# The sample's tile moved from the ninth place of the retention stage to the first

**Profiler page.** How to read it: one execution, slowest core, us unless ns; L and a number is a source line. 1 busy time by engine, 2 the same in 40 slices (tenths; PEclk the granted TensorE clock), 3 DMA queues, 4 the chain that set the end, 5 groups by cost and what they waited for, 6 DMA issues and landing times.

```text
span 888.4 us, 13739 instructions; the slowest of 8 cores (884.0 to 888.4 us)
## 1 busy us (share of the span) xinstructions
PE 815.2 (92%) x4936; PEld 427.8 (48%) x4936; DVE 365.3 (41%) x545; ACT 249.8 (28%) x469; POOL 216.6 (24%) x256
## 2 busy tenths in 40 slices
PE   2899977889889898979999999999999999999996
PEld 1754433444445444435555555555555544444443
DVE  2455435567676687864222212221222122222222
ACT  3577422343432434333111111111111111111111
POOL 3253324353554667542000000000000000000000
PEclk9999999999999999999999999999999999999999
DMA  9959707012111274211755546362222003323311
GB/s 207 229 143 195 156 1 122 25 66 77 61 72 49 79 143 138 93 71 66 167 71 72 80 63 87 57 95 31 42 41 32 1 1 119 119 95 119 118 60 60
DMA packets 23138, 78.25 MB, mean 88 GB/s; under 512 B 2640, under 2 KB 4432, under 8 KB 22304
## 3 DMA queue, kind: packets, MB, share of 16 engines
q0 software_dynamic: 7664, 27.92, 21.4%
q1 hardware_dynamic: 15120, 49.37, 16.3%
q10 hardware_dynamic: 288, 0.08, 0.0%
HBM read 85.68 MB, written 19.60 MB: 119 GB/s over the span
## 4 chain that ended last, share of the span: by engine, by line
PE 74%; ACT 6%; DVE 6%; issue 6%; POOL 5%; DMA 1%; DVEq 0%; ACTq 0%; POOLq 0%; SPq 0%
PE pb L884 18%; PE pb L840 18%; PE pb L844 18%; PE pb L635 6%; PE pb L644 5%; PE pb L751 4%; POOL sb_wd L464 2%; ACT sb_wd L1001 2%; DVE sb_wd L1062 1%; ACT sb_xs L952 1%; DMA sb_X<-xp 1%; POOL sb_ht L502 1%; POOL sb_wd L525 1%; ACT sb_wd L991 1%; PE pb L769 1%
## 5 line engine op out<-in xcount | busy, mean ns | idle before, releaser
L840 PE MATMUL pb<-sb_xt,sb_gu 128*128 128x422 bf16 (+1 forms) x880 | 176.8, 344 | 3.0 <-DVE sb_wd L1242 3.0
L844 PE MATMUL pb<-sb_xt,sb_gu 128*128 128x422 bf16 (+1 forms) x880 | 175.9, 343 | 0.0
L1250 DVE TENSOR_TENSOR sb_ht<-pb,sb_sgate 128x422 bf16<-128x422 f32 (+1 forms) x110 | 65.9, 599 | 249.6 <-PE pb L844 249.6
L884 PE MATMUL pb<-sb_wd,sb_ht 128*128 128x512 bf16 (+1 forms) x748 | 161.7, 379 | 0.0
L644 PE MATMUL pb<-sb_ht,sb_xt 128*128 128x512 bf16 (+2 forms) x560 | 130.5, 387 | 0.2 <-DVE sb_X L1191 0.2
L1009 ACT ACTIVATE sb_sgate<-pb 128x422 f32<-128x422 f32 (+1 forms) x110 | 57.6, 523 | 248.5 <-PE pb L840 248.4
L840 PEld LDWEIGHTS pb<-sb_xt,sb_gu 128*128 128x128 bf16 x880 | 85.6, 97 | 75.3 <-issue 4.1
L844 PEld LDWEIGHTS pb<-sb_xt,sb_gu 128*128 128x128 bf16 x880 | 85.7, 97 | 72.7 <-issue 0.8
L884 PEld LDWEIGHTS pb<-sb_wd,sb_ht 128*128 128x128 bf16 (+1 forms) x748 | 73.6, 99 | 87.9 <-issue 0.4
L635 PE MATMUL pb<-sb_xt,sb_wd 128*128 128x512 bf16 (+2 forms) x576 | 94.3, 324 | 12.8 <-DVE sb_ht L1140 7.0
L644 PEld LDWEIGHTS pb<-sb_ht,sb_xt 128*128 128x128 bf16 (+2 forms) x560 | 54.2, 100 | 61.4 <-issue 5.0
(11 more groups left out here) (107 smaller groups left out, 727.4 us busy)
## 6 DMA issues: line engine op xcount, KB each, us to landing
sb_X<-xp SPq DMA_DIRECT2D x32, 512.0 KB, 5.3
yp<-sb_X SPq DMA_DIRECT2D x32, 512.0 KB, 2.8
sb_gu<-gub POOLq DMA_DIRECT2D x22, 512.0 KB, 6.1
sb_X<-yp SPq DMA_DIRECT2D x16, 512.0 KB, 3.8
sb_wd<-wdb POOLq DMA_DIRECT2D x11, 512.0 KB, 9.3
sb_ht<-wretb POOLq DMA_DIRECT2D x4, 1024.0 KB, 23.2
sb_wd<-cwb POOLq DMA_DIRECT2D x3, 768.0 KB, 15.8
sb_wd<-srT SPq DMA_DIRECT2D x8, 256.0 KB, 3.0
```

The lines of the kernel that those rows point to most:

```text
L840: ins = e.matmul(PB[bg][:, :c1 - c0], lhsT=GU[:, f % 3, kc, 0:128], rhs=XT[:, kc, 16 + c0:16 + c1], start=(kc == 0), stop=(kc == 7))
L844: ins = e.matmul(PB[bu][:, :c1 - c0], lhsT=GU[:, f % 3, kc, 128:256], rhs=XT[:, kc, 16 + c0:16 + c1], start=(kc == 0), stop=(kc == 7))
L884: ins = e.matmul(PB[bk][:n, :], lhsT=HT[:, f, mcol(t):mcol(t) + n], rhs=WD[:, f, cb * 512:(cb + 1) * 512], start=(f == 0), stop=(f == NFF ...
L1250: e.tensor_tensor(out=HT[:, f, c0:c1], in0=PB[gu_banks(k)[1]][:, :c1 - c0], in1=sgate[:, k % 2, :c1 - c0], op=ALU.mult).then_inc(S["dve_ht ...
```

**Starting point.**

| | us |
|---|---|
| median of 3 runs (890.78, 891.5, 932.12) | 891.5 |
| the profiled execution | 890.23 |
| its span on core 1, the slowest | 888.4 |
| its spans on cores 0 to 7 | 888.2, 888.4, 884.5, 884.9, 886.5, 884.0, 887.1, 885.6 |
| stage 2 on core 1, from the first score products to the first FFN product | 145.6 to 392.8 |

**Computes.**

```python
xn = _rmsnorm(x, norm1_g); z = xn @ w_in                 # b_gate, c_gate, h, q, k, v, g
u = c_gate * h
conv_out = b_gate * sum(w_conv[j] * ext[:, j:j + L] for j in range(3))
# retention, chunk by chunk: S is the state of 8 heads, 64 x 64 each
scores = einsum('nihd,njhd->nhij', q, k) * decay
o = einsum('nhij,njhe->nihe', scores, v) + einsum('nihd,nhde->nihe', q * q_decay, S)
S_new = exp(L * log_gamma) * S + einsum('njhd,njhe->nhde', k * k_decay, v)
ret_out = silu(g) * groupnorm(o)
x = x + concatenate([conv_out, ret_out]) @ w_out
xn = _rmsnorm(x, norm2_g)
x = x + (silu(xn @ w_gate) * (xn @ w_up)) @ w_down
```

**Modification.** The list of places is written in another order, and two lines follow from it. `SIDX` becomes 1, the prompt tiles 1 to 8 move one place back, tiles 9 to 16 keep places 10 to 17, and every engine's own steps for the sample move with `SIDX`: the masked queries from item 9 to item 1, the 64 matmuls from item 10 to item 2, the eight state updates from items 10 to 17 to items 2 to 9, the first FFN loads from item 12 to item 4. SP's loop starts one turn earlier, since the first updated state is ready before any residual. The third edit keeps a wait from asking for more than 8 updates.

```diff
--- before.py
+++ after.py
@@ -24,7 +24,7 @@
 XCOLS = 2128
 MCOLS = 2112
 
-ORDER = [0] + list(range(1, 9)) + [SAMPLE] + list(range(9, 17))
+ORDER = [0, SAMPLE] + list(range(1, 17))
 SIDX = ORDER.index(SAMPLE)
 NORD = len(ORDER)
 
@@ -387,9 +387,10 @@
             e.dma_start(out=ncT, in_=cso[:, :, :].rearrange("p c n -> p (c n)")).then_inc(S["o_nc"], 16)
             load_s0(0)
             load_s0(1)
-            for i in range(4, NORD + 3):
-                store_x1(i - 3)
-                if i + 1 < NORD:
+            for i in range(3, NORD + 3):
+                if i >= 4:
+                    store_x1(i - 3)
+                if 4 <= i < NORD - 1:
                     x1_stored(w, i - 3)
                     w.wait_ge("act_xs2", i - 3)
                     load_x(L_RES + i, x_rows(ORDER[i + 1]), rows(ORDER[i + 1]))
@@ -713,7 +714,7 @@
                 pq = pbf(4)
                 w.wait_ge("pool_q", i)
                 w.wait_ge("act_QK", i - 1)
-                w.wait_ge("dve_s0t", i - SIDX - 1)
+                w.wait_ge("dve_s0t", min(8, i - SIDX - 1))
                 if i == SIDX:
                     for h in range(8):
                         ins = e.transpose(out=pq[:, h * 64:h * 64 + n],
```

**After the run.** Change in run time: -0.67%.

The changed kernel takes 885.5 us (median of 4 runs, 884.8 to 887.4) against 892.3 us before (median of 4; three of them are those shown above). The ratio is 0.9933, 95% interval 0.9908 to 0.9958: faster by some 6 us, within 2%. The profiled execution took 887.35 us. A second measurement on another chip gave 0.9953, interval 0.9923 to 0.9984; the two intervals overlap.

The account below looks back on a forecast made before the run. PE was taken as busy in the FFN stages, so only the retention stage could change: 890.2 - 2.4 (full clock) - 0.7 (slow stretches) = 887.1, median 1.3 above, said 888.5 us; forecast case 886.5 to 890.5, range 885 to 892.5.

Parts of the forecast that it names:

- The end: Last scores to first FFN product: 2.75 us instead of 6.35, as the last item becomes plain; -3.6 us.
- Rival 2: Another wait, such as masks or busy ACT, replaces line 1242 before the first FFN product; 890.3 us, chance 0.14.
- Entry: Item 1: the sample's wider q sum on POOL is no longer hidden by slack; +1.0 us.
- Distance 1 to 2: Scores of item 1 to item 2: 14.65 us against 11.02, DVE's masked queries ending after POOL's; +3.6 us.
- Distance 2 to 3: Scores of item 2 to item 3: PE waits for the first key mask; +2.0 us on 12.3.
- The window: Distances 3 to 10, with key masks and state updates: 3.8 us extra at full clock, against 3.2 before.
- Half clock: Stretches at 1.2 instead of 2.4 GHz: 7.5 us against 8.2 (front 4.3, two of 1.6 later, end none); -0.7 us.
- Rival 3: Slow stretches vanish as items 11 to 17 become plain: 3.3 us against 8.2, 884.2 us; chance 0.14.
- No instruction comes or goes: Whole change: the instruction count stays the same and all costs are of place.
- Rival 1: More slow-clock stretches than before, PE being emptier in the first three items: 11.4 us against 8.2, 892.3 us; chance 0.2.

Follow-up runs that it names:

- place8: Kernel before with the sample's tile at place 8 instead of 9 and the decay behind the loop left out: ratio 0.9955, -3.8 us on undisturbed cores.
- p9_early_update: Kernel before with the last state update in item 17 moved right behind the score masks: ratio 0.9970, -1.9 us on undisturbed cores.
- p1_end_wait: Changed kernel with a wait for ScalarE's squares put ahead of the first FFN product: ratio 0.9967 to the kernel before, -1.5 us on undisturbed cores.
- p1_dve_masks: Changed kernel with both halves of the sample's masked queries on VectorE, none on GpSimd: ratio 0.9877 to the kernel before, -5.7 us on undisturbed cores.
- p1_fill: Changed kernel with repeated value products and seven unread projections on TensorE at the front: ratio 0.9893 to the kernel before, -5.5 us on undisturbed cores.

**Why the prediction was right, and where it was not.**

The direction held, and so did the place of the gain and the sizes at full clock; the term for half clock did not. By its steps:

- **The end, -3.6 us**: 2.75 us after the last scores, as forecast, on each core. `place8` and `p9_early_update` show it from the kernel before, `p1_end_wait` from the changed one. Rival 2 is out in the changed kernel: the masks, next in line, show in `place8`, where a decay runs beside line 1180 (0.3 us), and no run of the changed kernel has them.
- **Entry, +1.0**: the q sum takes 2.38 us for 1.30, and the mean core reaches the first scores 1.1 us later. Single cores scatter by some 4 us there, so the 1.1 confirms the size only roughly.
- **Distance 1 to 2, 14.65**: 14.61, with the rows in the order given. The value rested on DVE's half ending after POOL's, and it ended 1.08 us after it; `p1_dve_masks` shows that POOL's half is what held it up. The rule of the Trainium skill, page "SBUF — State Buffer", section "SBUF: two separate sides", that the two engines lock each other out for a whole instruction, agrees with these rows (3.92 us beside POOL's 4.05, 1.21 alone).
- **Distance 2 to 3, 14.3 at full clock**: 13.98 at full clock, in `p1_fill`, with PE at the projection 3.31 us after the scores where I had said 3.35. In the changed kernel itself no core shows full clock there, and the distance is 15.6.
- **The window**: distances 14.94, 14.68, 15.07, 15.04, 15.03, 15.33 and 15.03 at full clock, 105.1 us together (the 15.04, distance 6 to 7, from `p1_end_wait`, since no core of the changed kernel shows it); plain, the same seven are 14.0 and six of 14.45, 100.7, so 4.4 us above them, forecast 3.8. Seven of 14.45 follow, but on four of the eight cores the first of them, 10 to 11, has a half-clock stretch (16.13).
- At full clock that is +1.1, +0.5 (234.9 for 234.4) and -3.6, together -2.0; forecast +1.0, +0.2 and -3.6, -2.4.
- **Half clock, -0.7**: this term was mis-sized. Averaged over the cores, slow stretches cost 7.1 us before (front 3.2, the rest between the scores 3.4, end 0.5) and 4.8 after (1.6, 3.1, 0), -2.3. I had sized it on core 1 alone, where the front had lost 1.7, and let it rise to 4.3. On the other cores it already lost more: 2.7 us in distance 1 to 2 on half of them, 1.6 in 2 to 3 on seven of eight. After the change every core has the 1.6 in 2 to 3 and none the 2.7, since the half-clock time of distance 1 to 2 falls into PE's waiting. Of the 3.1 after the front, 2.2 lie in the window, where I had put 3.2, and 0.8 in the item behind it, where I had put none. Rival 3, which let stretches go, was half true.
- **"No instruction comes or goes"** was wrong by one decay of 1.04 us, without cost.
- **The time**: forecast 3.0 us below the median of before, measured 6.0; the 885.5 lies just inside the range that ended at 885. Of the 3.0 between, 1.3 is in the mean core (-4.3: 1.6 more from half clock, 0.4 less at full clock, and rounding), and 1.7 I put down to the scatter of the slowest core, which is not shown: the other measurement of the same two kernels gave 0.9953, 4.2 us.
- **Luck**: the profiled execution took 887.35 us where the sum said 887.1 for it, but core 1, on which I had done the sum, got there by two misses that cancel. It reached the first scores 2.1 us later (forecast 1.0), and its distances together grew by 0.2 us (forecast 1.2: 0.2 at full clock and 1.0 of half clock). Its end is 5.4 us shorter, forecast 5.3.

Rival 1 is out in the form given: stretches did not reach the 11 us (6.2 on the worst core), though idle PE can bring them on, as `p1_fill` and `p1_end_wait` show from two sides.

Not tried: the entry's 1.1 us (a narrower q sum for the sample). Open: why the distance 6 to 7 has a stretch on all eight cores of the changed kernel.

**What to carry to other kernels.**

Work with side effects on later items (here eight state updates behind one tile) should end well before the pipeline's last item: its final wait is not hidden by a next item, and one place earlier was enough for most of the gain. Two engines that hold each other up, as DVE and POOL did here (3.92 us for 1.21), are not two engines for one short job; try both halves on the faster one. A short idle of TensorE can cost twice, once as itself and once as a half-clock stretch behind it, and a few products that nobody reads can be cheaper, here as long as they ran while the clock was still up.

**What the runs showed of the hardware.**

In many executions on two chips some cores ran at a granted clock of 0.81 from 134 us to about 295 us, and an item took 16.3 us where it took 15.0. It came in pairs of neighbours (0 and 1, 2 and 3, 4 and 5, 6 and 7): in each of the 166 executions of the experiments both cores of a pair had a mean granted clock below 0.975, or neither. In the profile of the changed kernel's second measurement these are cores 0 and 1 and cores 4 and 5, one pair on each die, without the other cores of the same die; in that of `place8` both pairs of one die. Core 0 and core 2 of the former profile, the stretch from 200 to 290 us (columns as in the earlier trace rows):

```profile
200.00:290.00 90.00, 86.80 (x539) 42.66 (x537) 65.68 (x95) 33.55 (x65) 54.50 (x46) 0.81 0.36 110
```

```profile
200.00:290.00 90.00, 77.83 (x561) 41.02 (x572) 67.46 (x97) 36.21 (x71) 54.30 (x45) 0.96 0.35 114
```

PE is busy for 86.8 us there against 77.8, of 90; an instruction of VectorE, ScalarE or GpSimd takes about the same time on both (0.69, 0.51 to 0.52 and 1.2 us on average). Such cores ended 7 to 12 us later (889.7 and 891.4 us against 879.9 and 882.3). What brings it on, the runs do not say.
